# A weight split moved from VectorE to GpSimd, and one filler product less, in a hybrid RWKV/GLA block on eight cores

## What was changed

The `w_lo` of the first part (u = 0) of each of the eight memory pieces is computed by GpSimd, in its queue in front of a solve (the last two behind the last solve), and no longer by VectorE behind the Gram matrices. The second part stays on VectorE. The product that reads it, and the ring slot that it frees, wait for GpSimd's semaphore. And one product of constants, instead of two, stands in front of the transposes of the decayed keys, in each step that makes keys.

```diff
-    MEM_DVE += (f"w_lo{_c}_0", f"w_lo{_c}_1", f"added{_c}_0", f"added{_c}_1")
+    MEM_DVE += (f"w_lo{_c}_1", f"added{_c}_0", f"added{_c}_1")
...
-            ring.freed[n] = self.by_dve, done_by(MEM_DVE, f"w_lo{n // 2 * 2 + 1}_{n % 2}")
+            c = n // 2 * 2 + 1
+            ring.freed[n] = (self.by_dve, done_by(MEM_DVE, f"w_lo{c}_1")) if n % 2 else (self.by_pool, c + 1)
...
-    def rest_w(self, dve, c, u):
-        dve.wait_ge(self.by_act, done_by(MEM_ACT, f"w_hi{c}_{u}"))
-        self.nc.vector.tensor_tensor(self.w_lo[:, :, :], self.weights(dve, c, u), self.w_hi[:, :, :].bitcast(F32),
+    def rest_first(self, pool, c):
+        pool.wait_ge(self.by_act, done_by(MEM_ACT, f"w_hi{c}_0"))
+        if c:
+            pool.wait_ge(self.by_pe, done_by(MEM_PE, f"half{4 * c - 1}"))
+        self.nc.gpsimd.tensor_tensor(self.w_lo[:, :, :], self.weights(pool, c, 0), self.w_hi[:, :, :].bitcast(F32),
+                                     ALU.subtract).then_inc(self.by_pool, 1)
+
+    def rest_second(self, dve, c):
+        dve.wait_ge(self.by_act, done_by(MEM_ACT, f"w_hi{c}_1"))
+        self.nc.vector.tensor_tensor(self.w_lo[:, :, :], self.weights(dve, c, 1), self.w_hi[:, :, :].bitcast(F32),
                                      ALU.subtract).then_inc(self.by_dve, 1)
...
     def product(self, pe, c, u, e):
-        pe.wait_ge(self.by_dve, done_by(MEM_DVE, f"w_lo{c}_{u}"))
+        if u:
+            pe.wait_ge(self.by_dve, done_by(MEM_DVE, f"w_lo{c}_1"))
+        else:
+            pe.wait_ge(self.by_pool, c + 1)
...
             keys.bonus(nxt)
-            for _ in range(2):
+            for _ in range(1):
                 mm(bank[:, 0, :], const["ident"], k.idle, start=True, stop=True)
             keys.turn_keys(nxt)
...
 def rwkv_gpsimd(nc, pool, k, t, memory):
     for c in range(1, NC):
+        if c >= 2:
+            memory.rest_first(pool, c - 2)
         solve(nc, pool, t, c)
         merges(nc, pool, k, t, c)
+    memory.rest_first(pool, LAST - 1)
+    memory.rest_first(pool, LAST)
...
# VectorE: core(c), close(LAST), finish(LAST)
         if after is not None:
             keys.grams(after)
-        if c:
-            memory.rest_w(dve, c - 1, 0)
         if nxt is not None:
             keys.roots(nxt)
...
-                    memory.rest_w(dve, c - 1, 1)
+                    memory.rest_second(dve, c - 1)
...
-        memory.rest_w(dve, LAST, 1)
+        memory.rest_second(dve, LAST)
...
     def finish(c):
-        memory.rest_w(dve, LAST, 0)
         enter(c)
```

More of the change, by code:

```diff
@@ L898, in __init__ @@
         self.landed = [sem(f"landed{m}") for m in range(MC)]
-        self.by_pe, self.by_act, self.by_dve = (sem(f"by_{n}") for n in ("pe", "act", "dve"))
+        self.by_pe, self.by_act, self.by_dve, self.by_pool = (sem(f"by_{n}") for n in ("pe", "act", "dve", "pool"))
         for n in range(MEM_PIECES // 2):
-            ring.freed[n] = self.by_dve, done_by(MEM_DVE, f"w_lo{n // 2 * 2 + 1}_{n % 2}")
+            c = n // 2 * 2 + 1
+            ring.freed[n] = (self.by_dve, done_by(MEM_DVE, f"w_lo{c}_1")) if n % 2 else (self.by_pool, c + 1)
     def open(self, ctx, tok, squares, h, bank):
@@ L1712, in merges, with rwkv_gpsimd @@
                                     ALU.mult).then_inc(t.gram_pool, 1)
-def rwkv_gpsimd(nc, pool, k, t):
+def rwkv_gpsimd(nc, pool, k, t, memory):
     for c in range(1, NC):
+        if c >= 2:
+            memory.rest_first(pool, c - 2)
         solve(nc, pool, t, c)
         merges(nc, pool, k, t, c)
+    memory.rest_first(pool, LAST - 1)
+    memory.rest_first(pool, LAST)
 class KeysVector:
@@ L1978, in _ @@
             def _(pool):
-                rwkv_gpsimd(nc, pool, k, t)
+                rwkv_gpsimd(nc, pool, k, t, memory)
             @block.vector
```

## The program it belongs to

```python
def hybrid_layer(x, mem, ...):
    h = rms_norm(x, norm_mix_g)
    z = h @ w_in
    o_gla = gla_mixer(z[..., :N_GLA_COLS], ...)
    o_rwkv = rwkv7_mixer(z[..., N_GLA_COLS:], ...)     # state recurrence over 1024 tokens, in 8 chunks of 128
    x = x + jnp.concatenate([o_gla, o_rwkv], axis=-1) @ w_out
    x = x + memory_cross_attention(rms_norm(x, norm_mem_x_g), rms_norm(mem, norm_mem_g), wq_mem, wkv_mem, wo_mem)
    x = x + swiglu_ffn(rms_norm(x, norm_ffn_g), w_gate_up, w_down)
    return x

def memory_cross_attention(h, mem_n, wq, wkv, wo):
    ...
    k, v = jnp.split(mem_n @ wkv, 2, axis=-1)          # this product is spread over the RWKV chunks
    ...
```

## The kernel as it stood

| What | Value |
|---|---|
| median time (2 runs, 782.76 to 784.3) | 783.53 us |
| profiled execution, time | 782.52 us |
| profiled execution, span of the slowest core (core 0) | 780.8 us |
| spans of the eight cores | 767.3 to 780.8 us |
| mean granted clock of the cores | 0.912 to 0.928 |
| TensorE busy | 709.4 us (91%) |
| VectorE busy | 412.3 us (53%) |
| ScalarE busy | 350.6 us (45%) |
| GpSimd busy | 190.1 us (24%) |
| VectorE L970, `w_lo` 128x1024, x16 | 1215 ns each (median) |
| GpSimd L605, the same operation in the projection, 128x512, x54 | 1330 ns each (mean) |
| L1487, the two products of constants, x24 instructions in six steps | 592 ns each (median, overlapping) |

### One profiled run, no edit

How to read it: one execution, slowest core, us unless ns; L and a number is a source line. 1 busy time by engine, 2 the same in 40 slices (tenths; PEclk the granted TensorE clock), 3 DMA queues, 4 the chain that set the end, 5 groups by cost and what they waited for, 6 DMA issues and landing times. The chain is left out here.

```text
span 780.8 us, 14225 instructions; the slowest of 8 cores (767.3 to 780.8 us)
## 1 busy us (share of the span) xinstructions
PE 709.4 (91%) x6044; PEld 590.9 (76%) x6044; DVE 412.3 (53%) x510; ACT 350.6 (45%) x499; POOL 190.1 (24%) x326
## 2 busy tenths in 40 slices
PE   4899999999999888699999999999996888899995
PEld 3688888878778776488879778788874567688884
DVE  3440320233574646545677675652308644688784
ACT  3643220222553536534556545522224444766673
POOL 1522422321222650731245271614000000000000
PEclk9897999999999988858999999997968899988898
DMA  8314212110012027000030003003114982699960
GB/s 253 130 52 97 64 46 81 55 55 27 28 55 83 7 50 235 8 8 9 10 116 9 12 11 117 9 9 99 66 60 123 316 316 60 235 294 330 342 246 28
DMA packets 34081, 81.00 MB, mean 104 GB/s; under 512 B 20433, under 2 KB 21474, under 8 KB 27234
## 3 DMA queue, kind: packets, MB, share of 16 engines
q1 hardware_dynamic: 34018, 80.09, 32.2%
HBM read 78.50 MB, written 1.57 MB: 103 GB/s over the span
## 5 line engine op out<-in xcount | busy, mean ns | idle before, releaser
L417 PE MATMUL banks<-proj_h_hi,proj_w_hi 128*128 128x512 f32 (+2 forms) x344 | 131.0, 381 | 2.8 <-DVE proj_h_lo L753 2.8
L417 PE MATMUL banks<-proj_h_lo,proj_w_hi 128*128 128x512 f32 (+2 forms) x344 | 128.1, 372 | 0.0
L417 PE MATMUL banks<-proj_h_hi,proj_w_lo 128*128 128x512 f32 (+2 forms) x344 | 128.1, 372 | 0.0
L2341 DVE TENSOR_TENSOR tail_w_lo<-ring,tail_w_hi 128x2048 fp32r<-128x2048 f32 x45 | 102.7, 2291 | 30.1 <-ACT tail_w_hi L2258 29.9
L605 POOL TENSOR_TENSOR proj_w_lo<-proj_w,proj_w_hi 128x512 fp32r<-128x512 f32 x54 | 70.6, 1330 | 165.6 <-ACT proj_w_hi L466 165.3
L2258 ACT CAST tail_w_hi<-ring 128x2048 fp32r<-128x2048 f32 x45 | 85.5, 1909 | 34.3 <-PE tail_bank L2138 22.9
L466 ACT CAST proj_w_hi<-proj_w 128x512 fp32r<-128x512 f32 x54 | 30.8, 618 | 115.0 <-PE banks L417 115.0
L417 PEld LDWEIGHTS banks<-proj_h_hi,proj_w_hi 128*128 128x128 f32 x344 | 68.5, 199 | 14.3 <-issue 3.8
L417 PEld LDWEIGHTS banks<-proj_h_hi,proj_w_lo 128*128 128x128 f32 x344 | 68.3, 199 | 11.0
L417 PEld LDWEIGHTS banks<-proj_h_lo,proj_w_hi 128*128 128x128 f32 x344 | 68.4, 199 | 10.2 <-issue 0.2
L1693 POOL TENSOR_TENSOR shared<-shared 64x14 f32<-64x14 f32 (+6 forms) x112 | 39.3, 351 | 147.8 <-DMA shared<-raw_blocks 139.7
(11 more groups left out here) (371 smaller groups left out, 1469.4 us busy)
## 6 DMA issues: line engine op xcount, KB each, us to landing
ring<-in_units SPq DMA_DIRECT2D x53, 1024.0 KB, 10.1
proj_w<-in_w_in SPq DMA_DIRECT2D x27, 512.0 KB, 3.9
z_rwkv<-in_x SPq DMA_DIRECT2D x8, 512.0 KB, 11.8
consts<-in_consts SPq DMA_DIRECT2D x1, 576.0 KB, 6.1
shared<-raw_blocks SPq DMA_DIRECT2D x8, 64.0 KB, 2.1
solved_blocks<-shared SPq DMA_DIRECT2D x8, 64.0 KB, 1.9
rwkv_hu_wt<-in_mem SPq DMA_DIRECT2D x1, 512.0 KB, 4.6
rwkv_abk<-in_mem SPq DMA_DIRECT2D x1, 512.0 KB, 6.8
```

Source lines behind the costliest of these rows:

```text
L417: mm = nc.tensor.matmul(bank[:, u, h, 0:width], a[:, u, kt, :], b[:, kt, cols], start=(kt == 0 and m == 0), stop=(kt == KD - 1 and m == 2))
L2341: tt(w_lo[:, u, :], ring.unit(dve, n, UNIT)[:, 0, :], w_hi[:, u, :].bitcast(F32), ALU.subtract).then_inc(w_split, 1)
```

## Measured

Change in run time: +0.74%.

The changed kernel takes 788.61 us (median), the kernel before 783.08 us in the same comparison: ratio 1.0074, 95% interval 1.0059 to 1.009. It is slower by about 5.8 us by the ratio, well under 2%. The profiled execution took 790.56 us; its slowest core, core 5, spans 788.8 us, and the mean of its eight core spans is 778.1 us, against 773.8 us in the profile before.

The account below looks back on a forecast made before the run. TensorE, in program order, was taken to pace the chunk steps of about 33 us. Moving rests gave 0 us, the work sum about -0.5 us, clock falls +1.5 to +4.5 us: 785.5 us predicted, range 778 to 795 us.

Parts of the forecast that it names:

- the clock behind the removed product: TensorE, key-making steps: gaps of about 2.2 us lower the clock, one to three falls on the slowest core, +1.5 to +4.5 us.
- Moving the rests gains nothing: VectorE behind the Gram matrices: 1.22 us freed per step only lengthens its 1.28 us idle for TensorE's logits; gain 0 us.
- the seven that were claimed: Seven of the eight removed VectorE operations were said only to lengthen VectorE's idle time before TensorE's logits.
- GpSimd is idle before each solve: GpSimd, idle 12.46 us before a solve, takes the estimated 2.7 us rest without delaying the solve or the product needing it.
- The removed product's work comes back only as waiting: TensorE before the decayed keys: 0.94 us less, seven times, 6.6 us, mostly becomes waits of about 2.2 us; work sum about -0.5 us.
- The faster side: Clock holds and VectorE's earlier freedom advances the decayed keys, so the products' time returns in six steps: 5.6 us, about 778 us.

## Afterwards

### Why the prediction was right in its direction and missed one of its two causes

The kernel got slower by a ratio of 1.0074 (1.0059 to 1.009), about 5.8 us. The cause that the runs establish is one collision in the last of the eight chunk steps: GpSimd computes the rest (`w_lo`) of memory piece 6 just while VectorE makes the entry state of chunk 6, the state of the recurrence as it enters that chunk. On core 5, the slowest, that VectorE product takes 1.77 us instead of 0.42 us, and TensorE waits 2.57 us for it instead of 1.21 us. In the mean of the cores the interval between the steps of chunks 5 and 6 grows from 22.96 to 24.51 us. With all eight rests moved and both products of constants kept, the ratio was 1.0044 (1.0015 to 1.0073), and the mean of the eight core spans rose from 774.6 to 778.7 us. With piece 6's rest put back on VectorE and the seven others moved, the ratio was 1.0002 (0.9968 to 1.0036). With only piece 6's rest moved, the mean of the core spans rose from 765.5 to 767.9 us. The second candidate is the removed product of constants: its work had kept TensorE's clock up. The traces show this effect, but what it adds to the time is not told from nothing.

**The time: 785.5 us, between 778 and 795 us, most likely within 2%.** This was 2 us above the time before; measured were 788.61 us. Direction and range held, in part by luck: the cause that was priced, the clock behind the removed product, is not the one that the runs show to cost the most, and the one that costs the most was put at 0 us.

**Moving the rests gains nothing, since VectorE waits for TensorE right behind.** The outcome held. With the rest gone VectorE idles 1.12 us for ScalarE and still 1.28 us for TensorE, and the seven rests other than piece 6's, moved alone, gave the ratio of 1.0002. The reason holds for fewer of them than the seven that were claimed: in the trace before, five of the eight rests stand right in front of the square-root work and the wait for TensorE's logits.

**GpSimd is idle before each solve, so the rest fits there, and costs 0 us.** This is the step that failed. It held for the solves: after the rest GpSimd still idles 12.84 us before a solve of core 0. But it asked only whether GpSimd has the time, and not what VectorE runs at that moment. In the last step GpSimd does not wait for the entry state; it starts when its merges and ScalarE's rounding are done, 0.84 us ahead of it on core 5. Two engines then read and write SBUF at once. In the 24 core traces of the three kernels that have the collision, VectorE's 128x256 product took 1.76 to 2.18 us and ended 0.28 or 0.29 us after GpSimd's. The Trainium skill, page "SBUF — State Buffer", section "SBUF: two separate sides", says that a VectorE operation with two SBUF inputs and a GpSimd operation that reads SBUF take the port pair they share for a whole instruction, and that the loser is blocked; this trace agrees, with 0.42 us grown to 1.77 and to 2.18 us. The same was to be read before the change, in VectorE's last product for the decayed keys on core 0. It took 0.69 us in the step at 365 us, where GpSimd idled, and 1.21 us in the next one, while GpSimd ran its merges:

```profile
365.88 0.69 DVE L1804 SCALAR_TENSOR_TENSOR shared<-shared 128x512 f32<-128x512 f32 x1
...
396.26 4.14 POOL L1711 TENSOR_TENSOR shared<-shared,consts 128x256 f32<-128x256 f32 x4
...
398.60 1.21 DVE L1804 SCALAR_TENSOR_TENSOR shared<-shared 128x512 f32<-128x512 f32 x1
```

The duration of the GpSimd operation itself was guessed well, 2.7 us against 2.35 us; VectorE takes 1.22 us. (The Trainium skill, page "GPSIMD Engine Reference", section "4.1 Engine selection", gives about twice VectorE's time for two-input operations, and the trace agrees with 1.93 times.)

**What the collision costs beyond its 1.5 us.** The interval behind it, from chunk 6 to 7, is longer in the mean of the cores too: 29.5 us after the change, 28.8 and 29.9 us in the two other kernels that have the collision, against 27.3 us before. But it varies without any collision as well: 27.1 us with all rests but piece 6's moved, 26.5 and 26.8 us with no and one product of constants, and 28.7 us with three. It was over 28 us on 19 of 24 cores with the collision and on 10 of 40 without. The difference in it is the time that TensorE spends at 1.2 GHz, 10.2 us before and 19.3 us after on core 5. So the collision seems to prolong that stretch, but not each time: on one core with all rests moved a wait of 2.97 us was followed by the 27.4 us of most cores before. In the profiles of the whole change and of the kernel before, the two intervals together give 3.8 us of the mean core's 4.3 us.

```profile
541.70:561.00 19.30, 17.40 (x272) 16.12 (x271) 7.63 (x16) 5.68 (x12) 0.00 (x0) 0.94 0.13 39
```

is the stretch on core 5 of the kernel before, from 8 us behind the product that waits for the entry state to the next one of its kind (busy time of PE, PEld, DVE, ACT, POOL, then the clock), and

```profile
548.70:571.80 23.10, 21.27 (x272) 19.82 (x271) 6.51 (x15) 5.67 (x12) 2.35 (x1) 0.75 0.04 6
```

is the same stretch after the change: the same 272 instructions of TensorE, 3.8 us longer, at a mean clock of 0.75 instead of 0.94.

**The removed product's work comes back only as waiting, and the longer waits bring the clock down in one to three steps, at 1.5 us each.** The mechanism is in the traces. With the product alone removed, TensorE's mean wait for the decayed keys went from 0.76 to 1.45 us, and 6 of 24 middle steps (the three from chunk 1 to chunk 4, on the eight cores) rose to 34.3 to 34.7 us, about 1.5 us over the 32.8 us of before; in the changed kernel 7 of 24 did. Ahead of each of these 13 stands a wait of 1.70 to 2.12 us, while no wait for the keys in the middle steps before was over 1.27 us. With no product 21 of 24 were long, with three none. With two products two of 96 were, both on one core, behind a wait of another kind.

Three sizes were off. The product stood in six steps and not in seven (TensorE has 12 instructions less, two for each), which makes 5.6 us and not 6.6 us. The waits had been put too high, at 2.2 us; in the middle steps they were mostly 1.2 or 1.7 us, with 2.1 us in some, because the decayed keys came a little sooner. So a core had none to two long middle steps, and with the product alone removed the steps without a fall became 0.36 us shorter, where no gain had been expected. In that profile gain and loss nearly cancel: the mean of all middle steps is 32.92 us, against 32.79 us. In the time of the slowest core the effect is small: a ratio of 1.0044 (0.9999 to 1.0089) with one product less, 1.0064 (1.0021 to 1.0107) with two less and 0.9993 (0.9947 to 1.0039) with one more. The first of these is not told from no effect; what speaks for it is the count of long steps in the traces, and that two products less are slower clear of the noise.

**The faster side: VectorE's freedom pulls the decayed keys forward, 778 us.** It did not. Moved alone, the rests left TensorE's wait for the keys at 0.76 us, as before.

What stays open: why the decayed keys come sooner with one product less was not tried. On core 0 VectorE's first product of the three took 0.69 us instead of 1.12 us there, since it ran ahead of GpSimd's merges, which fits. How much of the 0.74% belongs to each cause can't be told closer than the intervals allow.

### What to carry to other kernels

Before an operation is moved to an idle engine, look at which operations of the other engines it will run beside, at the moment when its own waits end, and not at where it ran before: with VectorE and GpSimd, every two-input product on the critical path that it can meet has to be priced at up to the length of the GpSimd operation (here 2.18 us beside one of 2.35 us). Idle time in front of the old place tells what the move can gain; if VectorE waits for TensorE right behind it, that is nothing. And work that TensorE does for nothing in front of a wait is mostly not a cost that can be taken back until the wait itself is shorter: here 0.94 us less of it gave back 0.36 us in the steps where the clock held, and took about 1.5 us in those where it fell.

### What the runs showed of the hardware that was not expected

- A 128x256 f32 product of VectorE, 0.41 us alone, took 1.76 to 2.18 us when a 2.35 us GpSimd subtraction had started 0.45 to 0.86 us earlier; it ended about 0.3 us after it. With three products of constants and nothing moved, it met GpSimd's merges on four of the eight cores and took 0.58 to 0.95 us.
- After waits of TensorE of 1.7 to 2.1 us between stretches of dense work the granted clock fell in some steps (to a mean of 0.59 over 4.2 us on core 0 after the change) and not in others with a wait of the same length: a wait of 1.70 us on core 0 at 401 us lay in a step of 34.3 us, the same wait on core 1 at 400 us in one of 32.8 us.
